# All projection products first in each step of the three dilations, the turns, scores and value products of the other tiles behind them

## The chip, the cores and the metric

The kernel runs on one core of one Trainium2 chip. The metric is the device time of one execution in microseconds (us); the lower, the better. The kernel before takes 2869.47 us (median of 3 runs, 2868.82 to 2869.72).

## The reference, cut to what matters

One encoder layer on a sequence of 2048 tokens with 1024 channels: a conditioned norm, a token mixer with two attentions, and a mixture of experts. The change is in the token mixer's first attention alone:

```python
DIL_PAIRS = ((128, 1), (512, 4), (2048, 16))      # window, dilation; 4 heads of 64 each
p = h @ w_in
qa, ka, va, qb, kb, vb, ga, gb = jnp.split(p, IN_SPLITS, axis=-1)
o_a = dilated_attention(rope(heads(qa, 12), positions), rope(heads(ka, 12), positions), heads(va, 12))
o_b = band_attention(rope(heads(qb, 8), ...), ..., SWA_WINDOW, SWA_BLOCK, sink_logits)
# band_attention, per tile of queries:
s = einsum(q, k) * dh ** -0.5          # each query sees the keys at most `window` away
e = exp(where(mask, s, NEG_INF) - m);  o = einsum(e, v) / sum(e)
```

## The kernel before

The attention stage goes through 128 tiles of 128 tokens (`STEPS`): eight passes of 16 tiles, each pass for two heads. The first 96 tiles (groups g = 0, 1, 2) belong to the three dilations, two passes each; the last 32 (g = 3) to the windowed attention with a sink, which holds two units of work per tile. Queries of g = 0 and 1 see 256 keys per tile, those of g = 2 see 128 (`KEYS`).

The loop is a software pipeline of four tiles. In step T, TensorE projects tile T (`gs[1]`, called g), turns the rotated queries and keys of tile T - 1 (`gs[2]`, g1), makes the scores of tile T - 2 (`gs[3]`, g2), and turns the probabilities and makes the value products of tile T - 3 (`gs[4]`, g3). `schedule` calls each engine's own `step` for T = 0 to 131, with Python constants, so the order on each engine is the order written in its `step`. The engines are held together by semaphores alone.

One projection (`project`, line 1824) is 24 matmuls into one bank: 8 slices k of the 1024 channels, three products each (high times high, high times low, low times high, because float32 values are split in two parts). TensorE's step before, for a dilated tile:

1. slices 0 to 3 (waits for the low part of the hidden tile from GpSimd, `h_lo_ready`)
2. in one step of eight, the small product of `late_sum` (line 1846), which has nothing to do with attention
3. the two turns of tile T - 1 into `bank[2]` (lines 1853, 1854; waits for `rot_done` from VectorE)
4. slices 4 and 5
5. the turns of the probabilities of tile T - 3 into `E_ps` (line 1872; waits for `exp_done` from ScalarE): four for 256 keys, two for 128
6. the scores of tile T - 2 into `S_ps` (line 1891; four matmuls; waits for `qk_ready` and `masked` from VectorE)
7. slices 6 and 7, whose last matmul raises `proj_done`
8. the value products of tile T - 3 into `O_ps` (line 1911; waits for `eT_ready` from ScalarE): eight for 256 keys, four for 128

VectorE's step: rotate tile T - 1 (lines 1374 to 1378), wait for `qkT_done`, copy the turned queries and keys out of `bank[2]` (lines 1432 and 1434; the second raises `qk_ready`), add one piece of `late_sum` (`late_add`, lines 1388 and 1390, in steps 0 to 63), in one step of eight `late_take`, then mask (1453), maximum (1458), negated maximum (1464) of tile T - 2, and copy the value products of tile T - 3 out (1474). The scores of tile T - 2 wait for `qk_ready` at T, which is raised by the copies of tile T - 1 in the same step: the keys of a tile's neighbours belong to its window.

ScalarE's step: the high part of hidden tile T + 1 (`raise_tile`, 908), a piece of the weights (915), the turned probabilities out of `E_ps` into `eT` (1013), the projection out of its bank (982 to 987), the exponentials of tile T - 2 (1022). GpSimd's step: the low part of hidden tile T + 1 (781), then the low part of the weight piece (788), which the next pass needs.

Of the kernel before, what the change touches and what calls it, by code (L numbers as in the profile page):

```python
# [16 lines left out]
P = 128  # L17
# [101 lines left out]
def body(nc, A, out, ctx):  # L119
# [293 lines left out]
    def units(g):  # L413
        return (0,) if g < 3 else (0, 1)
# [41 lines left out]
    def late_piece(T):  # L456
        return T if isinstance(T, int) and 0 <= T < LATE else None
# [824 lines left out]
    def _(dve):  # L1282
# [135 lines left out]
        def step(T, c, gs, loads):  # L1418
            g1, g2, g3 = gs[2], gs[3], gs[4]
            if second_pair(T) is not None:  # L1420
                share(second_pair(T), 1, o_row[c][1], esk[c][1])
            if g1 is not None:
                S = T - 1
                if g1 < 3:
                    rotary(S, g1)

                dve.wait_ge(sem("qkT_done"), S + 1)
                t = tile_of(S)
                q = qst[1 - c]
                tb = bank[2]  # L1430
                for pair in range(1 if g1 < 3 else 2):
                    nc.vector.tensor_copy(q[:, pair, :], tb[:, pair * P:(pair + 1) * P])
                if g1 < 3:
                    last = nc.vector.tensor_copy(kT_dil[:, ds(HD + t * P, P)], tb[:, P:2 * P])
                else:
                    nc.vector.tensor_copy(kT_swa[0:HD, ds(P + t * P, P)], tb[0:HD, 2 * P:3 * P])
                    last = nc.vector.tensor_copy(kT_swa[HD:P, ds(P + t * P, P)], tb[0:HD, 2 * P:3 * P])
                last.then_inc(sem("qk_ready"), 1)
            if late_piece(T) is not None:
                late_add(T)  # L1440
            if late_due(T, 3) is not None:
                late_take(late_due(T, 3))
            for u in (0, 1):
                if g2 is not None and u in units(g2):
                    S = T - 2
                    n = unit(g2, S, u)
                    dve.wait_ge(sem("s_done"), n + 1)
                    w = KEYS[g2]
                    e = e_sb[u][:, :, 0:w]
                    src, mk = S_ps[:, :, 0:w], mask_dil if g2 < 3 else mask_swa  # L1450
                    keys = slice(HD, HD + w) if g2 == 2 else slice(0, w)
                    m = mk[:, ds(mask_index(g2, tile_of(S)), 1), keys].broadcast_to([P, 2, w])
                    nc.vector.tensor_tensor(e, src, m, ALU.add).then_inc(sem("masked"), 1)
                    if g2 == 3 and u == 1 and gs[1] is not None:
                        rotary(T, 3)
                    dve.wait_ge(sem("masked"), n + 1)
                    wait(dve, sem("max_ready"), n)
                    nc.vector.tensor_reduce(mx[:], e, AX.X, ALU.max).then_inc(sem("maxed"), 1)
                    dve.wait_ge(sem("maxed"), n + 1)

                    wait(dve, sem(f"o_out{c}{u}"), 8 * (S - c) if u == 0 else 8 * (S - c) - 8 * SWA_T0)
                    negm = o_row[c][u][:, :, HD:HD + 1].rearrange("p h a -> p (h a)")
                    if g2 < 3:
                        nc.vector.tensor_scalar(negm, mx[:], -SCALE, None, ALU.mult).then_inc(sem("max_ready"), 1)
                    else:
                        head = ((S // TT) % 2) * 4 + 2 * u
                        nc.vector.scalar_tensor_tensor(negm, mx[:], -SCALE, nsink[:, ds(head, 2)], ALU.mult, ALU.min).then_inc(sem("nm_step"), 1)
                        dve.wait_ge(sem("nm_step"), n - SWA_T0 + 1)
                        nc.vector.tensor_tensor(snk[c][u][:], negm, sink_bc[:, ds(head, 2)], ALU.add).then_inc(sem("max_ready"), 1)  # L1469
                if g3 is not None and g3 < 3 and u == 0:  # L1470
                    n = unit(g3, T - 3, u)
                    dve.wait_ge(sem("pv_done"), n + 1)
                    src = O_ps[:, 0:P].rearrange("p (h m) -> p h m", h=2)
                    nc.vector.tensor_copy(o_row[1 - c][u][:, :, 0:HD], src).then_inc(sem("o_done"), 1)
                if g3 == 3 and u == 1:
                    share(unit(3, T - 3, 0), 0, o_row[1 - c][0], esk[1 - c][0])

            if gs[1] == 3 and g2 != 3:
                rotary(T, 3)
# [283 lines left out]
    def _(pe):  # L1763
# [56 lines left out]
        def project(T, c, g, ks):  # L1820
# [4 lines left out]
            if ks[-1] == KD - 1:  # L1825
                last.then_inc(sem("proj_done"), 1)

        def turn_output(n, u, scores):

            pe.wait_ge(sem("o_taken"), n - SWA_T0 + 1)  # L1830
            pe.wait_ge(sem("masked"), scores)
            pe.wait_ge(sem("o_done"), n - 1)
            nc.tensor.transpose(S_ps[:, u, O_COLS], o_turn[:], ident[:]).then_inc(sem("o_turned"), 1)

        def step(T, c, gs, loads):
            g, g1, g2, g3 = gs[1], gs[2], gs[3], gs[4]
            if g is not None:
                pe.wait_ge(sem("h_lo_ready"), 2 * T + 1)
                pe.wait_ge(sem("w_lo_ready"), TT * (T // TT) + TT)
                wait(pe, sem("proj_evicted"), T - 1)  # L1840
                project(T, c, g, (0, 1, 2, 3))
            if late_due(T, 2) is not None:
                i = late_due(T, 2)
                pe.wait_ge(sem("late_added"), KD * (i + 1))
# [4 lines left out]
            if g1 is not None:  # L1849
# [7 lines left out]
                    nc.tensor.transpose(tb[:, P:2 * P], qk_rot[:, P:2 * P], ident[:])  # L1857
                    last = nc.tensor.transpose(tb[0:HD, 2 * P:3 * P], qk_rot[:, 2 * P:2 * P + HD], ident[:])
                last.then_inc(sem("qkT_done"), 1)
            if g is not None:  # L1860
                pe.wait_ge(sem("h_lo_ready"), 2 * T + 2)
                project(T, c, g, (4, 5))
            two = (g2 == 3 or g3 == 3)
            for u in (0, 1):
                if g3 is not None and u in units(g3):
                    n = unit(g3, T - 3, u)
                    pe.wait_ge(sem("exp_done"), n + 1)
                    for h in range(2):
                        nj = KEYS[g3] // P
                        for j in range(nj):  # L1870
                            dst = E_ps[:, 0, (nj * h + j) * P:(nj * h + j + 1) * P] if g3 < 3 else E_ps[:, h, j * P:(j + 1) * P]
                            last = nc.tensor.transpose(dst, e_sb[u][:, h, j * P:(j + 1) * P], ident[:])  # L1872
                    last.then_inc(sem("eT_done"), 1)
                if g3 == 3 and u == 1:
                    turn_output(unit(3, T - 3, 0), 0, unit(3, min(T - 2, STEPS - 1), int(g2 is None)) + 1)
                if g2 is not None and u in units(g2):
# [15 lines left out]
                        else:  # L1892
                            last = nc.tensor.matmul(S_ps[:, h, 0:w], qst[c][at, u, :], kT_swa[at, ds(t * P, w)], start=True, stop=True)  # L1893
                    last.then_inc(sem("s_done"), 1)
                if g is not None:
                    if u == 0:
                        project(T, c, g, (6,) if two else (6, 7))
                    elif two:
                        project(T, c, g, (7,))
                if g3 is not None and u in units(g3):  # L1900
                    S = T - 3
                    n = unit(g3, S, u)
# [258 lines left out]
```

## Time and profile before

| | |
|---|---|
| Median of 3 runs | 2869.47 us (2868.82 to 2869.72) |
| Span of the profiled execution | 2865.6 us |
| Between the span and the median | 3.9 us |
| Attention, three dilations | about 90 to 714 us of the span |
| Attention with sink | about 714 to 1030 us |
| Branch gates, output projection, routing | about 1030 to 1870 us |
| Experts and the final norm | about 1870 us to the end |

The span goes from the first to the last instruction of one execution. The timeline lists instructions by their start, with the time that each took and, in square brackets, how long its engine stood idle before it and who released it. PE is TensorE's matmul side, PEld its weight loads, DVE is VectorE, ACT ScalarE, POOL GpSimd. "issue" as a releaser means that no semaphore was waited for. Matmuls are pipelined: the time of one (0.33 us) is longer than the distance to the next (0.17 us), so what a group of matmuls takes is read from start to start, not by adding durations.

### The profile page before, as it was taken

The numbers are of one execution on the slowest core, as the hardware profiler recorded it, in microseconds if no ns is written. First come the engines' busy times: TensorE is split into PE (matmuls) and PEld (weight loads), VectorE is DVE, ScalarE is ACT, GpSimd is POOL, SyncE is SP. The second block draws the span as 40 slices with busy tenths as digits, with TensorE's granted clock in tenths as the row PEclk, the third lists the DMA queues.
The fourth block names the chain that finished last, engine by engine and source line by source line (L and its number), as shares of the span: only waits on it lengthen the run. The fifth ranks groups of instructions, "written<-read, shape, count | busy, mean of one in ns | idle before, by whom it ended". The sixth has DMA issues, their size and how long they took to land.

```text
span 2865.6 us, 44996 instructions
## 1 busy us (share of the span) xinstructions
PE 2654.5 (93%) x14049; PEld 2197.1 (77%) x14051; DVE 1678.7 (59%) x2956; ACT 1510.4 (53%) x2813; POOL 917.6 (32%) x748
## 2 busy tenths in 40 slices
PE   4899999999999968999999799479999999999977
PEld 3888889999777747888887688358788888888853
DVE  6666777555777765454521344567765635375856
ACT  6555767676666643443431322146665635365856
POOL 4455556665222222444443111001111111111115
PEclk8999999999999988999999899689999999999989
DMA  6222222111000024344332544268987846486998
GB/s 257 58 65 67 65 63 66 28 31 29 23 21 14 14 69 139 119 146 135 130 108 80 203 152 164 80 250 329 351 294 264 307 146 234 146 303 245 384 390 340
DMA packets 191116, 451.94 MB, mean 158 GB/s; under 512 B 36111, under 2 KB 86327, under 8 KB 188941
## 3 DMA queue, kind: packets, MB, share of 16 engines
q1 hardware_dynamic: 171980, 389.46, 38.3%
q0 software_dynamic: 14400, 52.44, 5.0%
q10 hardware_dynamic: 4608, 8.39, 0.8%
q8 instruction: 75, 1.23, 0.2%
q14 instruction: 53, 0.43, 0.0%
HBM read 380.01 MB, written 70.21 MB: 157 GB/s over the span
## 4 chain that ended last, share of the span: by engine, by line
PE 73%; DVE 9%; issue 7%; DMA 6%; ACT 4%; SPq 1%; POOL 1%; DVEq 0%; ACTq 0%; POOLq 0%
PE bank L1824 16%; PE bank L2069 13%; PE bank L1953 6%; PE bank L1997 5%; DMA sb_w_in<-in_w_gate_up 4%; PE S_ps L2080 3%; PE E_ps L2080 3%; PE S_ps L1953 3%; PE E_ps L1953 3%; PE O_ps L1911 2%; PE E_ps L1872 2%; PE S_ps L1891 2%; PE S_ps L1893 2%; PE S_ps L1997 2%; PE O_ps L1964 1%
## 5 line engine op out<-in xcount | busy, mean ns | idle before, releaser
L781 POOL TENSOR_TENSOR sb_h_lo<-sb_hT,sb_h_hi 128x512 fp32r<-128x512 f32 x256 | 380.1, 1507 | 482.3 <-ACT sb_h_hi L908 482.3
L2069 PE MATMUL bank<-sb_gu,sb_x_hiT 128*128 (+1 forms) x1568 | 494.3, 397 | 11.9 <-DVE sb_x_loT L1696 9.0
L1824 PE MATMUL bank<-sb_w_hi,sb_h_hi 128*128 128x384 f32 x1024 | 381.9, 373 | 1.0 <-DVE sb_hT L1324 0.9
L2069 PEld LDWEIGHTS bank<-sb_gu,sb_x_hiT 128*128 128x128 f32 x1568 | 293.4, 189 | 74.8 <-issue 11.4
L1824 PE MATMUL bank<-sb_w_hi,sb_h_lo 128*128 128x384 f32 x1024 | 343.8, 336 | 0.0
L1824 PE MATMUL bank<-sb_w_lo,sb_h_hi 128*128 128x384 f32 x1024 | 343.3, 335 | 0.0
L1682 DVE TENSOR_TENSOR sb_gu<-sb_w_in,sb_gu 128x1024 f32 (+1 forms) x256 | 301.3, 1221 | 64.8 <-ACT sb_gu L1177 62.8
L826 POOL TENSOR_TENSOR sb_g_lo<-sb_g_raw,sb_g_hi 128x1408 fp32r<-128x1408 f32 x64 | 212.4, 3341 | 334.6 <-ACT sb_g_hi L1052 334.6
L1177 ACT ACTIVATE sb_gu<-sb_w_in 128x1024 f32 (+1 forms) x256 | 257.2, 1060 | 107.6 <-DMA sb_w_in<-in_w_gate_up 87.8
L2069 PE MATMUL bank<-sb_gu,sb_x_loT 128*128 (+1 forms) x784 | 307.6, 392 | 0.0
L1824 PEld LDWEIGHTS bank<-sb_w_hi,sb_h_hi 128*128 128x128 f32 x1024 | 192.5, 188 | 63.9 <-issue 58.9
L908 ACT ACTIVATE sb_h_hi<-sb_hT 128x512 fp32r<-128x512 f32 x256 | 210.0, 871 | 1.5 <-POOL sb_v_swa L811 1.5
L1824 PEld LDWEIGHTS bank<-sb_w_lo,sb_h_hi 128*128 128x128 f32 x1024 | 193.4, 189 | 0.0
L1824 PEld LDWEIGHTS bank<-sb_w_hi,sb_h_lo 128*128 128x128 f32 x1024 | 192.2, 188 | 0.0
L1022 ACT ACTIVATE sb_e_sb<-sb_e_sb,sb_o_row 128x256 f32<-128x256 f32 (+2 forms) x320 | 166.7, 526 | 45.4 <-DVE sb_snk L1469 43.1
L866 POOL COPY sb_gi<-sb_gather_idx 128x1 int32 (+1 forms) x51 | 15.7, 308 | 498.4 <-PE S_ps L2059 431.3
L2069 PEld LDWEIGHTS bank<-sb_gu,sb_x_loT 128*128 128x128 f32 x784 | 148.0, 189 | 33.3
L1013 ACT ACTIVATE sb_eT<-E_ps 128x512 f32<-128x512 f32 (+2 forms) x160 | 102.0, 637 | 100.4 <-PE E_ps L1872 100.3
L1691 DVE TENSOR_TENSOR sb_dn_lo<-sb_w_in,sb_dn_hi 128x1024 fp32r<-128x1024 f32 x128 | 150.0, 1221 | 6.7 <-ACT sb_dn_hi L1191 5.5
L876 POOL DMA_INDIRECT y_d<-sb_y_sb,sb_si x49 | 57.1, 1165 | 267.6 <-ACT sb_y_sb L1206 267.6
L1191 ACT ACTIVATE sb_dn_hi<-sb_w_in 128x1024 fp32r<-128x1024 f32 x128 | 131.1, 1068 | 17.5 <-DMA sb_w_in<-in_w_expert_down 17.2
L982 ACT ACTIVATE sb_qk_raw<-bank 128x256 f32<-128x256 f32 (+1 forms) x128 | 51.0, 399 | 158.9 <-PE bank L1824 158.9
(384 smaller groups left out, 5931.6 us busy)
## 6 DMA issues: line engine op xcount, KB each, us to landing
sb_w_in<-in_w_gate_up SPq DMA_DIRECT2D x256, 512.0 KB, 6.0
sb_w_in<-in_w_expert_down SPq DMA_DIRECT2D x128, 512.0 KB
sb_g_raw<-in_w_gb SPq DMA_DIRECT2D x64, 704.0 KB, 4.0
sb_late_w<-in_w_ada SPq DMA_DIRECT2D x64, 256.0 KB, 2.8
sb_yp<-y_d SPq DMA_DIRECT2D x16, 1024.0 KB, 26.0
sb_w_raw<-in_w_qkv SPq DMA_DIRECT2D x112, 96.0 KB, 2.0
sb_x_round<-in_x SPq DMA_DIRECT2D x4, 2048.0 KB, 17.8
sb_hT<-in_w_ada SPq DMA_DIRECT2D x4, 2048.0 KB, 18.0
```

The costliest lines, as they stand in the source:

```text
L781: nc.gpsimd.tensor_tensor(h_lo[c][:, ks], tile_src(g, T, ks), h_hi[c][:, ks].bitcast(F32), ALU.subtract).then_inc(sem("h_lo_ready"), 1)
L826: nc.gpsimd.tensor_tensor(g_lo[c][:, cols], g_raw[j][:], g_hi[c][:, cols].bitcast(F32), ALU.subtract).then_inc(sem("g_lo_ready"), 1)
L908: nc.scalar.activation(h_hi[c][:, ks], tile_src(g, T, ks), ACT.Copy).then_inc(sem("h_hi_ready"), 1)
L1022: last = nc.scalar.activation(e_sb[u][:, h, 0:w], e_sb[u][:, h, 0:w], ACT.Exp, bias=row[:, h, HD:HD + 1], scale=SCALE, accum_out=row[:, h, ...
L1177: nc.scalar.activation(gu[:, ds(gu_row(e, 0, k), 1), :], w_in[slot][:].rearrange("p (a n) -> p a n", a=1), ACT.Copy).then_inc(sem("gu_hi_r ...
L1682: nc.vector.tensor_tensor(gu[:, ds(gu_row(e, 1, k), 1), :], raw, gu[:, ds(gu_row(e, 0, k), 1), :].bitcast(F32), ALU.subtract).then_inc(sem ...
L1691: nc.vector.tensor_tensor(dn_lo[:, k, :], w_in[(KD + k) % RING][:], dn_hi[:, k, :].bitcast(F32), ALU.subtract).then_inc(sem("dn_lo_ready"), 1)
L1824: last = nc.tensor.matmul(bank[c][:, 0:PASS_COLS].rearrange("p (a m) -> p a m", a=1), x[c][:, k, :], w[:, ds(row + k, 1), :], start=(k == ...
L1953: nc.tensor.matmul(PS[4 * c + j][:].rearrange("p (a n) -> p a n", a=1), w[:, col:col + P], x[:, k:k + 1, :], start=(k == 0 and a == 0), st ...
L1997: last = nc.tensor.matmul(PS[2 * c + j][:], x[c][:, k, :], w[:, k, j * 512:(j + 1) * 512], start=(k == 0 and a == 0), stop=(k == KD - 1 an ...
L2069: last = nc.tensor.matmul(PS[j][:].rearrange("p (a n) -> p a n", a=1), x[:, k, :], gu[:, ds(gu_row(e, part, k), 1), j * DE:(j + 1) * DE], ...
L2080: last = nc.tensor.matmul(PS[4 + j][:], x[:, k, :], w[:, k, j * 512:(j + 1) * 512], start=(k == 0 and a == 0), stop=(k == KE - 1 and a == 2))
```

## The change

In the steps in which neither tile T - 2 nor tile T - 3 belongs to the sink attention (`two` is false: T = 0 to 97), TensorE's step is put in another order: all eight slices of the projection first; then the turns of the probabilities of T - 3 (moved into `turn_probs`); then, where it is due, the `late_sum` product; the two turns of T - 1; the scores of T - 2; the value products of T - 3. The steps with `two` keep their order. VectorE's `late_add` moves ahead of the wait for `qkT_done`, in all steps that have one. No instruction is added or removed.

```diff
@@ VectorE, step
                 if g1 < 3:
                     rotary(S, g1)
-
+            if late_piece(T) is not None:
+                late_add(T)
+            if g1 is not None:
                 dve.wait_ge(sem("qkT_done"), S + 1)
...
                 last.then_inc(sem("qk_ready"), 1)
-            if late_piece(T) is not None:
-                late_add(T)
@@ TensorE
+        def turn_probs(T, g, u):
+
+            pe.wait_ge(sem("exp_done"), unit(g, T - 3, u) + 1)
+            nj = KEYS[g] // P
+            for h in range(2):
+                for j in range(nj):
+                    dst = E_ps[:, 0, (nj * h + j) * P:(nj * h + j + 1) * P] if g < 3 else E_ps[:, h, j * P:(j + 1) * P]
+                    last = nc.tensor.transpose(dst, e_sb[u][:, h, j * P:(j + 1) * P], ident[:])
+            last.then_inc(sem("eT_done"), 1)
@@ TensorE, step
+            two = (g2 == 3 or g3 == 3)
             if g is not None:
...
                 project(T, c, g, (0, 1, 2, 3))
+                if not two:
+                    pe.wait_ge(sem("h_lo_ready"), 2 * T + 2)
+                    project(T, c, g, (4, 5, 6, 7))
+            if not two and g3 is not None:
+                turn_probs(T, g3, 0)
...
-            if g is not None:
+            if two and g is not None:
                 pe.wait_ge(sem("h_lo_ready"), 2 * T + 2)
                 project(T, c, g, (4, 5))
-            two = (g2 == 3 or g3 == 3)
             for u in (0, 1):
-                if g3 is not None and u in units(g3):
...
-                    last.then_inc(sem("eT_done"), 1)
+                if two and g3 is not None and u in units(g3):
+                    turn_probs(T, g3, u)
...
-                if g is not None:
-                    if u == 0:
-                        project(T, c, g, (6,) if two else (6, 7))
-                    elif two:
-                        project(T, c, g, (7,))
+                if two and g is not None:
+                    project(T, c, g, (6 + u,))
```

## Rows read from the trace of the kernel before

**Rows 1.** Stretches: length; PE, PEld, DVE, ACT, POOL busy (instructions); clock share; DMA; GB/s.

```profile
100.00:533.00 433.00, 431.62 (x2717) 386.11 (x2718) 303.33 (x717) 282.72 (x710) 242.24 (x192) 1.00 0.21 62
533.00:700.00 167.00, 166.93 (x1058) 156.57 (x1057) 87.07 (x294) 115.58 (x293) 106.03 (x89) 1.00 0.11 31
710.00:1000.00 290.00, 282.42 (x2017) 215.88 (x2016) 216.05 (x605) 174.64 (x509) 78.16 (x70) 1.00 0.07 18
1870.00:1960.00 90.00, 74.35 (x329) 60.41 (x330) 56.24 (x57) 48.34 (x60) 10.63 (x17) 0.89 0.72 265
```

**Rows 2.** Timeline, PE, one step with 256 keys: start, duration, line, out<-in.

```profile
484.91 0.42 PE L1824 MATMUL bank<-sb_w_hi,sb_h_hi 128*128 128x384 f32 x1
485.17 0.33 PE L1824 MATMUL bank<-sb_w_lo,sb_h_hi 128*128 128x384 f32 x1
...
486.90 0.34 PE L1824 MATMUL bank<-sb_w_hi,sb_h_lo 128*128 128x384 f32 x1
487.08 0.27 PE L1853 MATMUL bank<-sb_ident,sb_qk_rot 128*128 128x128 f32 x1
487.19 0.27 PE L1854 MATMUL bank<-sb_ident,sb_qk_rot 128*128 128x128 f32 x1
487.22 0.42 PE L1824 MATMUL bank<-sb_w_hi,sb_h_hi 128*128 128x384 f32 x1
...
488.35 0.60 PE L1872 MATMUL E_ps<-sb_ident,sb_e_sb 128*128 128x128 f32 x4
488.88 0.70 PE L1891 MATMUL S_ps<-sb_kT_dil,sb_qst 64*128 64x256 f32 x4
489.51 0.44 PE L1824 MATMUL bank<-sb_w_hi,sb_h_hi 128*128 128x384 f32 x1
...
490.66 1.00 PE L1911 MATMUL O_ps<-sb_v_dil,sb_eT 128*128 128x64 f32 x8
491.47 0.42 PE L1824 MATMUL bank<-sb_w_hi,sb_h_hi 128*128 128x384 f32 x1
```

**Rows 3.** Timeline, PEld, the weight load behind the scores of the step before.

```profile
482.95 0.19 PEld L1824 LDWEIGHTS bank<-sb_w_hi,sb_h_hi 128*128 128x128 f32 x1 [0.33 <-issue]
```

**Rows 4.** Timeline, DVE, ACT and POOL, in the step of rows 2.

```profile
486.14 2.14 ACT L908 ACTIVATE sb_h_hi<-sb_hT 128x512 fp32r<-128x512 f32 x2
487.34 3.51 POOL L781 TENSOR_TENSOR sb_h_lo<-sb_hT,sb_h_hi 128x512 fp32r<-128x512 f32 x2 [2.49 <-ACT sb_h_hi L908]
487.50 0.29 DVE L1432 COPY sb_qst<-bank 128x128 f32<-128x128 f32 x1 [0.87 <-PE bank L1854]
487.71 0.28 DVE L1434 COPY sb_kT_dil<-bank 128x128 f32<-128x128 f32 x1
488.98 0.60 ACT L1013 ACTIVATE sb_eT<-E_ps 128x512 f32<-128x512 f32 x1 [0.44 <-PE E_ps L1872]
489.63 0.69 DVE L1453 TENSOR_TENSOR sb_e_sb<-S_ps,sb_mask_dil 128x512 f32<-128x512 f32 x1 [0.18 <-PE S_ps L1891]
```

**Rows 5.** Timeline, a step of the sink attention: the scores wait for a copy.

```profile
908.31 0.28 DVE L1437 COPY sb_kT_swa<-bank 64x128 f32<-64x128 f32 x1
908.65 0.92 PE L1893 MATMUL S_ps<-sb_kT_swa,sb_qst 64*128 64x384 f32 x4 [0.25 <-DVE sb_kT_swa L1437]
```

**Rows 6.** Timeline, PE, the second turn in two following steps with 128 keys.

```profile
590.87 0.27 PE L1854 MATMUL bank<-sb_ident,sb_qk_rot 128*128 128x128 f32 x1
...
596.55 0.27 PE L1854 MATMUL bank<-sb_ident,sb_qk_rot 128*128 128x128 f32 x1
```

**Rows 7.** Timeline, DVE behind a late start: mask to the end of `late_add`.

```profile
423.75 0.67 DVE L1453 TENSOR_TENSOR sb_e_sb<-S_ps,sb_mask_dil 128x512 f32<-128x512 f32 x1
...
426.31 0.43 DVE L1378 TENSOR_TENSOR sb_qk_rot<-sb_qk_rot,sb_qk_tmp 128x256 f32<-128x256 f32 x1
...
427.67 2.01 DVE L1390 SCALAR_TENSOR_TENSOR sb_late_sum<-sb_late_w,sb_c_sil,sb_late_sum 128x512 f32<-128x512 f32 x1
```

**Rows 8.** Waits, 90 to 712 us: who for whom, us in total, times, longest.

```profile
PE bank L1853 <- DVE sb_qk_rot L1378: 3.9, 5, 1.2
```

More of the change, by code:

```diff
@@ L1859, in step @@
                 last.then_inc(sem("qkT_done"), 1)
-            if g is not None:
+            if two and g is not None:
                 pe.wait_ge(sem("h_lo_ready"), 2 * T + 2)
                 project(T, c, g, (4, 5))
-            two = (g2 == 3 or g3 == 3)
             for u in (0, 1):
-                if g3 is not None and u in units(g3):
[L1866 to L1872, printed above, removed]
-                    last.then_inc(sem("eT_done"), 1)
+                if two and g3 is not None and u in units(g3):
+                    turn_probs(T, g3, u)
                 if g3 == 3 and u == 1:
```

## The prediction

> **What bounds the kernel now.** I read three views in this order. First the busy times by stretch, at the dilated tiles, the only place where the change acts: TensorE is busy for 431.62 of 433 us and 166.93 of 167 us there, at a clock share of 1.00, which is the 2.4 GHz level, while VectorE has 303.33 us (70%), ScalarE 65% and GpSimd 56% of the first stretch [rows 1]. So the time of this stage is the length of TensorE's own sequence, and an edit is worth what it does to that sequence. Next the waits: TensorE waits for the rotation at the turns five times in the whole stage, 3.9 us together [rows 8]; no other semaphore wait of it is of that size. Third the timeline of one step, from start to start, because a pipelined matmul's duration says nothing of what it costs.
>
> The step of 256 keys goes from 484.91 to 491.47, 6.56 us [rows 2]. Its parts: the first 12 projections 2.17; the two turns 0.14 until the next group starts; 6 projections 1.13; four probability turns 0.53; scores 0.63; 6 projections 1.15; eight value products 0.81. Inside a group a projection costs (486.90 - 485.17) / 10 = 0.173 us and a turn 0.11 [rows 2]. A group of projections starts slowly: its second matmul comes 0.26 us (487.22 to 487.48, as 484.91 to 485.17) after its first, so a restart costs some 0.09 us. A step of 128 keys takes 596.55 - 590.87 = 5.68 us [rows 6].
>
> **What the change removes.** Two of the three projection groups of a step disappear into the first. The 24 projections then cost 2.17 + 12 x 0.173 = 4.25 us, against 2.17 + 1.13 + 1.15 = 4.45: 0.20 us are saved per step. Between the probability turns and the scores the row shape changes (128 rows to 64), and 0.53 - 4 x 0.11 = 0.09 us are lost there now; behind that place there will be an idle engine, so this loss falls into the new wait and I count it as saved too. The change of shape behind the scores stays (0.63 us where four matmuls at a turn's distance would be 0.44); only the follower differs, value products and no longer a projection. No row of before shows value products straight behind scores of this shape, so I bound it: 0.63 as behind the scores now, 0.53 as at the other change of shape [rows 2]. I take 0.63, since the load that waits has the same full shape.
>
> **What it adds.** One wait. The scores of tile T - 2 wait for `qk_ready` at T, which VectorE raises after it has copied the two turns of the same step. Now 4 + 2 projections and the probability turns, 488.88 - 487.19 = 1.69 us, lie between the second turn and the scores and hide the copies. In the new order nothing lies between them: TensorE's queue is in order, so scores, value products and the whole next projection stand behind that wait. Its length from rows: the second turn starts at 487.19, the first copy at 487.50, the second copy runs from 487.71 to 487.99 [rows 2, 4]; from the end of such a copy to the scores that waited for it the sink stage shows 908.65 - 908.59 = 0.06 us [rows 5]. Together 0.31 + 0.21 + 0.28 + 0.06 = 0.86 us. The two copies are VectorE's and it stands idle for 0.87 us ahead of them [rows 4], so nothing of this can be had earlier.
>
> **The new step of 256 keys**: 4.25 (projection) + 0.44 (four probability turns) + 0.11 (first turn to second) + 0.86 (second turn to scores) + 0.63 (scores) + 0.81 (value products) = 7.10 us, against 6.56: 0.54 us more. With 128 keys the parts that differ are the same ones (two restarts, the shape change, the copies), so 5.68 becomes 6.22.
>
> **What could be late next, and is not.** The probabilities: ScalarE starts its copy 0.63 us after the first probability turn and needs 0.60 [rows 2, 4]; the value products follow that turn 0.44 + 0.11 + 0.86 + 0.63 = 2.04 us later, so this wait stays covered by 0.8 us. The hidden tiles: ScalarE raises the next-but-one tile 3.8 us after the scores (those stood a step earlier, 488.88 - 6.56 = 482.32; the raising starts at 486.14), GpSimd begins 1.20 later and ends 3.51 later, that is 8.5 us after the scores; the projection that needs it starts 0.63 + 0.81 + 7.10 = 8.54 us after them, and its second half 2 us later still. It is just enough; the weight piece behind it (it matters once in 16 steps) may cost up to half a microsecond, five times. VectorE: it rotates and now runs `late_add` ahead of the copies. From mask to the end of the rotation 426.31 + 0.43 - 423.75 = 2.99 us, the mask starts 489.63 - 488.88 = 0.75 after the scores, and the longest `late_add` shown is 2.01 [rows 2, 4, 7]: 5.75 us after the scores VectorE is ready, and the copies are due 0.63 + 0.81 + 4.25 + 0.44 + 0.11 + 0.31 = 6.55 after them. A margin of 0.8 us in the 62 steps that have it; in the other place it delayed the mask, but TensorE did not wait for that. The two steps in which `late_take` also multiplies by a gain keep some half a microsecond of wait, at the turns before and at the copies after: nothing either way. SP's queue: its stores follow the value products and its loads run a step or more ahead; no load gets nearer to its use.
>
> **The sum.** 96 steps have scores behind a turn in the new order (T = 2 to 97): 96 x 0.54 = 51.8 us. From this go the waits for the rotation in the first steps, 3.9 less the two gain steps' 1.1 [rows 8], 2.8 us, since the turns then come 2.1 us later. Step 97 turns a sink tile with two copies more, +0.5. So +49 us on the profiled span, 2865.6 to some 2915; with the 3.9 us around the span, the median goes from 2869.5 to **2918 us**.
>
> **Bounds.** Downward: the cheap handover to the value products, 96 x 0.10 = 10 us, and no restart cost behind the wait, 96 x 0.06 = 6 us: 2902. Upward: VectorE 0.3 us late in the 62 steps with `late_add`, 19 us, and 3 us of weight pieces: 2940.
>
> **A rule weighed against a row.** The weight load behind the scores waits 0.33 us for nothing that a semaphore shows [rows 3]; it starts when the scores are through. The Trainium skill, TensorE: Matmul & The Clock Gate, Step-by-step: what each phase is for, says that the engine pulls a weight load ahead of matmuls in flight if their row groups do not conflict or the load goes to the background buffer. By that rule the value products' loads could run under the scores; the row speaks against it for this shape, and I go by the row. By the rule the sum would be 2886 us (worked out below), by the row 2918.
>
> **The rivals.**
>
> *The copies cost less than the restarts* (faster). If TensorE got from the second turn to the scores in 0.32 us or less, the change would break even (0.86 - 0.54); if the wait were wholly hidden (0.11), it would gain 0.75 - 0.54 = 0.21 us a step, 20 us: 2849. For it: the restarts and the shape change are real, 0.29 us a step. Against it: VectorE's first copy alone starts 0.31 us after the second turn [rows 2, 4], and the wait is on the second. 4%.
>
> *The new order does not bind* (no change, 2869): the stage would have to be bound by something other than TensorE's sequence, or the gain and the wait cancel. Against it: 99.7% busy [rows 1]. 3%.
>
> *VectorE becomes the late one* (slower still): `late_add` now stands ahead of the copies. From 0.8 us of delay on it is paid in full; one microsecond more than the rows show, 62 x 0.2 to 0.5, gives 2930 to 2950. 5%.
>
> *The value products' load is hidden* under the scores, as a load between two projections is: 96 x 0.33 = 32 us less than my sum, 2886, which is still slower than before. The row of the load speaks against it [rows 3]. 3%. (The Trainium skill's rule cited above is the one that would bring this about.)
>
> *The clock falls*. A stretch in which TensorE is busy for 83% has a clock share of 0.89, one with 97% has 1.00 [rows 1]. The new stage would be busy for about 92%, with waits of 0.5 us, which is nearer to the sink stage. If it fell to 0.9, some 650 us would grow by a tenth: 2980. 2%.
>
> **Chances.** The forecast has 83%. Its range with both bounds is 2902 to 2940, and that holds the time 8 times in 10 with part of the late VectorE. A measurement of this kernel tells 0.2% (6 us) from no change. Faster by more than that 4%, within it 3%, slower by more 93%.
>
> **What would show it.** Right: projections in unbroken groups of 24 over 4.25 us; 0.86 us from the second turn to the scores, and a wait of the scores for `sb_kT_dil` in all 96 steps; steps of 7.1 and 6.2 us; the sink stage as it was. Wrong: scores that start within 0.4 us of the second turn, a step below 6.56 us, value products less than 0.6 us behind the scores, copies that start later than 0.31 us after the turns, or a clock share under 1.00.

## The result, and the profile after

| | before | after |
|---|---|---|
| Median | 2869.47 us (2867.24 to 2870.88, 5 runs) | 2928.05 us (2927.06 to 2928.97, 5 runs) |
| Ratio after to before | | 1.0204, 95% interval 1.0191 to 1.0216 |
| Span of the profiled execution | 2865.6 us | 2926.7 us |
| Step of 256 keys | 6.56 us | 7.20 us |
| Step of 128 keys | 5.68 us | 6.33 us |

The change makes the kernel 2.0% slower, 58.6 us by the medians. The forecast was 2918 us, slower, in a range of 2902 to 2940.

First the busy times by stretch after the change: start and end, length, then busy us (instructions) of PE, PEld, DVE, ACT and POOL, the clock share, the DMA share, GB/s. They answer to [rows 1].

```profile
100.00:575.00 475.00, 437.22 (x2734) 390.35 (x2735) 264.38 (x720) 282.73 (x711) 222.41 (x195) 1.00 0.20 57
575.00:755.00 180.00, 163.73 (x1026) 152.63 (x1027) 82.14 (x288) 112.17 (x285) 100.63 (x85) 1.00 0.11 27
```

TensorE was busy for 99.7% of the dilated tiles [rows 1]; now it is busy for 437.22 of 475 us (92%) and 163.73 of 180 us (91%), at the same clock share of 1.00, the 2.4 GHz level. The holes are new, the work is not. TensorE's waits between 90 and 780 us say what they are (engine, tile, line, releaser: total us, times, longest); they answer to [rows 8], and these are all:

```profile
PE S_ps L1899 <- DVE sb_kT_dil L1436: 55.6, 95, 1.0
PE S_ps L1899 <- DVE sb_kT_swa L1439: 1.1, 1, 1.1
PE bank L1869 <- DVE sb_qk_rot L1378: 0.2, 1, 0.2
```

Ninety-five times the scores wait for the second copy of VectorE, 55.6 us together, and in step 97, which turns a tile of the sink attention, they wait once more, for 1.1 us; the wait for the rotation at the turns is all but gone (0.2 us, once, where it was 3.9). The timeline of a step of 256 keys after the change, TensorE's matmuls with VectorE's operations that matter and the one weight load that waits, to be laid beside [rows 2] to [rows 4]:

```profile
503.72 0.42 PE L1824 MATMUL bank<-sb_w_hi,sb_h_hi 128*128 128x384 f32 x1
...
505.85 0.75 DVE L1390 SCALAR_TENSOR_TENSOR sb_late_sum<-sb_late_w,sb_c_sil,sb_late_sum 128x512 f32<-128x512 f32 x1
...
507.98 0.60 PE L1835 MATMUL E_ps<-sb_ident,sb_e_sb 128*128 128x128 f32 x4
508.41 0.27 PE L1869 MATMUL bank<-sb_ident,sb_qk_rot 128*128 128x128 f32 x1
508.52 0.27 PE L1870 MATMUL bank<-sb_ident,sb_qk_rot 128*128 128x128 f32 x1
508.83 0.29 DVE L1434 COPY sb_qst<-bank 128x128 f32<-128x128 f32 x1 [2.23 <-PE bank L1870]
509.04 0.28 DVE L1436 COPY sb_kT_dil<-bank 128x128 f32<-128x128 f32 x1
...
509.38 0.70 PE L1899 MATMUL S_ps<-sb_kT_dil,sb_qst 64*128 64x256 f32 x4 [0.58 <-DVE sb_kT_dil L1436]
510.01 0.97 PEld L1916 LDWEIGHTS O_ps<-sb_v_dil,sb_eT 128*128 128x128 f32 x8 [0.33 <-issue]
510.01 1.10 PE L1916 MATMUL O_ps<-sb_v_dil,sb_eT 128*128 128x64 f32 x8
510.92 0.42 PE L1824 MATMUL bank<-sb_w_hi,sb_h_hi 128*128 128x384 f32 x1
```

Read from start to start: projection 4.26 us, probability turns 0.43, first turn to second 0.11, second turn to scores 0.86, scores 0.63, value products 0.91; sum 7.20. The value products and the next projection wait for no semaphore here and start behind the scores all the same: the order is kept, so the wait is paid by all of them. The step of 128 keys goes the same way: from scores to scores it is 650.87 - 644.53 = 6.34 us here (6.32 to 6.35 in nearly all), and the scores again start 0.85 us behind the second turn:

```profile
644.53 0.49 PE L1899 MATMUL S_ps<-sb_kT_dil,sb_qst 64*128 64x128 f32 x4 [0.58 <-DVE sb_kT_dil L1436]
644.95 0.66 PE L1916 MATMUL O_ps<-sb_v_dil,sb_eT 128*128 128x64 f32 x4
645.42 0.42 PE L1824 MATMUL bank<-sb_w_hi,sb_h_hi 128*128 128x384 f32 x1
...
650.02 0.27 PE L1870 MATMUL bank<-sb_ident,sb_qk_rot 128*128 128x128 f32 x1
650.87 0.49 PE L1899 MATMUL S_ps<-sb_kT_dil,sb_qst 64*128 64x128 f32 x4 [0.58 <-DVE sb_kT_dil L1436]
```

### The profile page after: what moved, and what is told of

It reads as the page before. It is cut to its first block, busy times and chain, and to the rows that moved or that the text cites. A ratio compares the mean times of both kernels' runs of the same rounds, so it can differ in the third digit from the quotient of the medians.

```text
span 2926.7 us, 44996 instructions
## 1 busy us (share of the span) xinstructions
PE 2659.9 (91%) x14049; PEld 2199.4 (75%) x14051; DVE 1639.9 (56%) x2956; ACT 1508.3 (52%) x2813; POOL 889.5 (30%) x748
## 4 chain that ended last, share of the span: by engine, by line
PE 74%; DVE 9%; DMA 6%; issue 6%; ACT 3%; SPq 1%; POOL 1%; ACTq 0%; DVEq 0%; POOLq 0%
PE bank L1824 15%; PE bank L2074 14%; PE bank L1958 6%; PE bank L2002 4%; PE S_ps L2085 4%; PE E_ps L2085 4%; PE O_ps L1916 3%; PE S_ps L1958 3%; PE E_ps L1958 3%; DMA sb_w_in<-in_w_gate_up 2%; PE S_ps L1899 2%; PE E_ps L1835 2%; PE S_ps L1901 2%; DMA sb_w_in<-in_w_expert_down 2%; PE S_ps L2002 2%
## 5 line engine op out<-in xcount | busy, mean ns | idle before, releaser
L781 POOL TENSOR_TENSOR sb_h_lo<-sb_hT,sb_h_hi 128x512 fp32r<-128x512 f32 x256 | 360.4, 1430 | 564.7 <-ACT sb_h_hi L908 564.7
L1824 PE MATMUL bank<-sb_w_hi,sb_h_hi 128*128 128x384 f32 x1024 | 363.3, 355 | 0.9 <-DVE sb_hT L1324 0.9
L1682 DVE TENSOR_TENSOR sb_gu<-sb_w_in,sb_gu 128x1024 f32 (+1 forms) x256 | 301.0, 1221 | 57.4 <-ACT sb_gu L1177 55.2
L1434 DVE COPY sb_qst<-bank 128x128 f32<-128x128 f32 x160 | 43.3, 287 | 241.3 <-PE bank L1870 238.0
```

Of the source, the lines that this page charges most:

```text
L781: nc.gpsimd.tensor_tensor(h_lo[c][:, ks], tile_src(g, T, ks), h_hi[c][:, ks].bitcast(F32), ALU.subtract).then_inc(sem("h_lo_ready"), 1)
L1682: nc.vector.tensor_tensor(gu[:, ds(gu_row(e, 1, k), 1), :], raw, gu[:, ds(gu_row(e, 0, k), 1), :].bitcast(F32), ALU.subtract).then_inc(sem ...
L1824: last = nc.tensor.matmul(bank[c][:, 0:PASS_COLS].rearrange("p (a m) -> p a m", a=1), x[c][:, k, :], w[:, ds(row + k, 1), :], start=(k == ...
```

## The experiments

The theory: TensorE's queue is in order, the copies between the turns and the scores of the same step have nothing left that covers them, and the whole loss is that. The rivals: `late_add`, which now stands ahead of the copies, makes VectorE late; or the bunching itself costs something, in the handovers between shapes, whatever the wait. The baseline of each ratio is the kernel before, run beside it.

### The two parts of the change, each alone (e1, e2)

e1 is the kernel before with only `late_add` ahead of the wait for `qkT_done`; e2 is the kernel after with `late_add` put back behind the copies.

```diff
@@ e1, against before (e2 is the reverse of it, against after)
+            if late_piece(T) is not None:
+                late_add(T)
             if g1 is not None:
                 dve.wait_ge(sem("qkT_done"), S + 1)
...
                 last.then_inc(sem("qk_ready"), 1)
-            if late_piece(T) is not None:
-                late_add(T)
```

> VectorE's half of the change alone: late_add ahead of the copies, TensorE's order as before. My theory (the exposed copies cost the time): TensorE still has 1.69 us of work between the second turn and the scores, which covers 0.86 us of copies even if late_add makes them start some 0.6 us later; 2869 us, at most 2880 where a long late_add reaches past the scores. Rival (late_add ahead of the copies is what makes the change slow): about 2928.

> TensorE's half of the change alone: the new order, with late_add behind the copies as before. My theory: all of the loss is here, 2928 us, within 5; VectorE has room on either side of the copies. Rival (late_add is what makes it slow): about 2870.

e1: 2867.48 us, ratio 0.9995 (0.9985 to 1.0004). e2: 2927.79 us, ratio 1.0201 (1.0184 to 1.0218), as slow as the whole change. Of TensorE's waits in e2, that of the scores:

```profile
PE S_ps L1898 <- DVE sb_kT_dil L1433: 55.2, 95, 0.6
```

The same wait, as often and as long (55.2 and 55.6 us), without `late_add` in the way. So all of the loss lies in TensorE's order, and the place of `late_add` is worth nothing that can be measured, in either order. The rival of the late VectorE falls.

### The order without the wait (e3, e4)

The scores of g = 2 use keys of their own tile alone, and those were copied a step earlier: there the wait can be loosened by one step with nothing else changed (e3). For 256 keys the window reaches into the next tile. e4 moves it: the scores of g = 0 and 1 read the keys one tile back, so that the wait can be loosened there too, but for the first tile of each pass; other keys are scored, in the same number.

```diff
@@ e3, against after
-                        pe.wait_ge(sem("qk_ready"), T)
+                        pe.wait_ge(sem("qk_ready"), T - 1 if g2 == 2 else T)
@@ e4, against after
-                        pe.wait_ge(sem("qk_ready"), T)
+                        pe.wait_ge(sem("qk_ready"), T - 1 if g2 == 2 or (g2 < 2 and tile_of(S) > 0) else T)
...
-... kT_dil[at, ds(t * P + (HD if g2 == 2 else 0), w)] ...
+... kT_dil[at, ds(HD + t * P if g2 == 2 else max(t - 1, 0) * P, w)] ...
```

> The changed kernel, but in the 32 steps whose scores see 128 keys they wait for the copies of the step before, not of the same step: these scores read their own tile's keys alone, so nothing is left out. My theory: from the second turn to the scores 0.2 us in place of 0.86, so those steps fall from 6.33 to about 5.68 us and the total by 32 x 0.65 = 21 us, to 2907; steps of 256 keys stay at 7.20. Rival (the bunch itself is slow, by the weight loads at its changes of shape): 6.33 and 2928 stay.

> The same with 256 keys: their scores read a window of keys that lies one tile further back, so that they too wait for the copies of the step before; the first tile of each pass keeps its window and its wait. The scores of the first two dilations are thus those of other keys, their cost is the same. My theory: 7.20 falls to 4.25 + 0.44 + 0.11 + 0.2 + 0.63 + 0.91 = 6.54 us in nearly all steps, and the total to about 2928 - 92 x 0.65 = 2868, that is to the kernel before: two restarts of the projection saved, one slow start of the value products added, little left. Rival (the bunch itself is slow): above 2900.

e3: 2906.27 us, ratio 1.0124 (1.0107 to 1.0141), as the theory had it. Its timeline, steps of 128 keys:

```profile
674.61 0.38 PE L1835 MATMUL E_ps<-sb_ident,sb_e_sb 128*128 128x128 f32 x2
...
674.93 0.27 PE L1870 MATMUL bank<-sb_ident,sb_qk_rot 128*128 128x128 f32 x1
675.13 0.49 PE L1899 MATMUL S_ps<-sb_kT_dil,sb_qst 64*128 64x128 f32 x4
...
680.27 0.38 PE L1835 MATMUL E_ps<-sb_ident,sb_e_sb 128*128 128x128 f32 x2
```

The scores start 0.20 us behind the second turn instead of 0.85, and the step takes 680.27 - 674.61 = 5.66 us instead of 6.33: 0.67 us less for 0.65 us of wait. The steps of 256 keys, which still wait, stay at 7.20.

e4: 2851.02 us, ratio 0.9932 (0.9916 to 0.9949). This missed the expected 2868 by 17 us, on the fast side. Its timeline, one step of TensorE's matmuls:

```profile
500.56 0.60 PE L1835 MATMUL E_ps<-sb_ident,sb_e_sb 128*128 128x128 f32 x4
500.99 0.27 PE L1869 MATMUL bank<-sb_ident,sb_qk_rot 128*128 128x128 f32 x1
501.10 0.27 PE L1870 MATMUL bank<-sb_ident,sb_qk_rot 128*128 128x128 f32 x1
501.30 0.70 PE L1899 MATMUL S_ps<-sb_kT_dil,sb_qst 64*128 64x256 f32 x4
501.93 1.10 PE L1916 MATMUL O_ps<-sb_v_dil,sb_eT 128*128 128x64 f32 x8
502.85 0.42 PE L1824 MATMUL bank<-sb_w_hi,sb_h_hi 128*128 128x384 f32 x1
...
507.12 0.60 PE L1835 MATMUL E_ps<-sb_ident,sb_e_sb 128*128 128x128 f32 x4
```

The step is 507.12 - 500.56 = 6.56 us, that of the kernel before to a hundredth. So the stage behaved as expected, and the 17 us are not in it. From the first scores of the sink to the end e4 takes 2138.2 us in its trace and the kernel after 2156.1: that is where they are, in the experts. Other scores give other token rows and another routing, and the costliest groups of e4's page list one expert block less (48 scatters of a block's result; 49 in the kernels before and after):

```profile
L876 POOL DMA_INDIRECT y_d<-sb_y_sb,sb_si x48 | 56.3, 1174 | 258.9 <-ACT sb_y_sb L1206 258.9
```

Two such scatters of e4 follow each other 1958.58 - 1940.76 = 17.82 us apart, which is what one block costs there. What e4 says of the order is read from its steps, and its median is no measure of it.

The second rival falls with e3 and e4, and with it the hope behind the bunching: without the wait the bunched step is exactly as long as the spread one. Where the two saved restarts went can be counted against [rows 2]: the projection takes 4.27 instead of 4.45 (0.18 saved); the four probability turns, the two turns and the step to the scores take 0.43 + 0.11 + 0.20 = 0.74 instead of 0.53 + 0.14 = 0.67 (0.07 given back); the value products take 0.92 instead of 0.81 (0.11 given back). The change of shape ahead of the scores costs some 0.1 us in both. What is given back at the turns was never lost: in the kernel before, the projection behind them starts only 0.03 us after the second turn, and its second matmul stands 487.48 - 487.19 = 0.29 us behind that turn, where a turn and a product at their usual distances make 0.11 + 0.173 = 0.28. So that restart cost 0.01 us and not 0.09.

### Covering the wait (e5, e6)

e5 puts the two turns ahead of the probability turns, so that those lie between the turns and the scores. e6 goes further: six slices of the projection, the turns, two slices, then probability turns, scores and value products.

```diff
@@ e5, against after
-            if not two and g3 is not None:
-                turn_probs(T, g3, 0)
...
+            if not two and g3 is not None:
+                turn_probs(T, g3, 0)
             if two and g is not None:
@@ e6, against e5
-                    project(T, c, g, (4, 5, 6, 7))
+                    project(T, c, g, (4, 5))
...
+            if not two and g is not None:
+                project(T, c, g, (6, 7))
             if not two and g3 is not None:
                 turn_probs(T, g3, 0)
```

> The changed kernel with the two turns of queries and keys ahead of the probability turns, so that these (0.44 us with 256 keys, 0.22 with 128) lie beside the copies. My theory: from the second turn to the scores it stays 0.86 us, but the probability turns are inside; steps of 6.76 and 6.11 us in place of 7.20 and 6.33, the total 62 x 0.44 + 32 x 0.22 = 34 us less, 2894. Rival (what is paid is not the copies but the bunch): 2928.

> Six slices of the projection, the two turns, the last two slices over the copies, then probability turns, scores and value products in one bunch: one group of projections less than before, the copies covered by 1.69 us as before. By the terms as measured so far: 3.21 + 0.14 + 1.13 + 0.53 + 0.63 + 0.91 = 6.55 us a step with 256 keys, the same as before, since the slow start that the projection had behind the scores is now that of the value products: 2867 us, within 5. Rival (each group of projections less saves 0.09 to 0.11 us): 2859.

e5: 2891.74 us, ratio 1.0083 (1.0068 to 1.0098). Steps of 6.77 and 6.10 us: four probability turns (0.43 us) hide 0.43 us of the wait, two hide 0.23. That is the theory's arithmetic, met to 3 us. In its trace the scores again start 0.85 us behind the second turn (497.33 to 498.18), now with the four probability turns inside.

e6: 2878.24 us, ratio 1.0031 (1.0019 to 1.0043), 11 us above what was expected. The copies are covered, and another wait has come up in its place (TensorE's matmuls and load, and ScalarE's copy):

```profile
452.23 0.60 PE L1835 MATMUL E_ps<-sb_ident,sb_e_sb 128*128 128x128 f32 x4
452.76 0.70 PE L1901 MATMUL S_ps<-sb_kT_dil,sb_qst 64*128 64x256 f32 x4
...
452.87 0.60 ACT L1013 ACTIVATE sb_eT<-E_ps 128x512 f32<-128x512 f32 x1 [0.99 <-PE E_ps L1835]
...
453.52 0.97 PEld L1918 LDWEIGHTS O_ps<-sb_v_dil,sb_eT 128*128 128x128 f32 x8 [0.46 <-ACT sb_eT L1013]
...
458.93 0.60 PE L1835 MATMUL E_ps<-sb_ident,sb_e_sb 128*128 128x128 f32 x4
```

The value products need the turned probabilities, and those come 453.52 - 452.23 = 1.29 us behind the first probability turn: ScalarE starts its copy 0.64 us after that turn and takes 0.60. Turns and scores fill 0.53 + 0.63 = 1.16 us of it. In the kernel before, two slices of the projection (1.15 us) stand between scores and value products besides: 490.66 - 488.35 = 2.31 us, which hide the 1.29 with 1.02 to spare [rows 2]. The step takes 458.93 - 452.23 = 6.70 us. I had counted the copies and not the second round trip through another engine, which the same bunching uncovers.

### The price of the shape change: scores over all rows (e7, e8, e10, e11)

The one cost that both orders share is the change from 128 rows to 64 and back. These kernels make the scores over all 128 rows: each head's queries stand in a slot of their own (`qst[c][:, h, :]`), whose other half is zero and is written once, and VectorE copies the turned queries in two halves. e10 and e11 do so for g = 2 alone (the scores of g = 0 and 1 read `qst[c][at, h, :]` and `kT_dil[at, ...]`, 64 rows); e10 has the zeros in the place of e7 and `late_add` ahead of the copies as in e1, e11 has `late_add` where it was and the zeros in VectorE's step 8.

```diff
@@ e7, against before; e8, against e6: GpSimd, ahead of the first step
+        for c in range(2):
+            ch(nc.gpsimd.memset(qst[c][:], 0.0))
...
-                for pair in range(1 if g1 < 3 else 2):
-                    nc.vector.tensor_copy(q[:, pair, :], tb[:, pair * P:(pair + 1) * P])
+                for pair in range(2):
+                    if g1 < 3:
+                        at = slice(pair * HD, (pair + 1) * HD)
+                        nc.vector.tensor_copy(q[at, pair, :], tb[at, 0:P])
...
-... matmul(S_ps[:, h, 0:w], qst[c][at, 0, :], kT_dil[at, ds(...)], ...)
+... matmul(S_ps[:, h, 0:w], qst[c][:, h, :], kT_dil[:, ds(...)], ...)
@@ e11, against before: as e7, but the zeros by VectorE in its step
+            if T == 8:
+                for q in qst:
+                    nc.vector.memset(q[HD:P, 0, :], 0.0)
+                    nc.vector.memset(q[0:HD, 1, :], 0.0)
```

> The order before, but the scores of the dilations as matmuls over all 128 rows: the queries of one head stand in a 128 x 128 tile whose other 64 rows are zero (set once), copied as two halves (VectorE 0.2 us more, covered). If it is the change of the row shape that costs 0.09 us ahead of the scores and 0.19 behind them: 6.56 falls to 6.28, the total by 96 x 0.28 = 27 us, to 2842. Rival (any change from projections to float32 matmuls costs that): 2869.

> Both: full rows for the scores, and six slices, turns, two slices, then the bunch. With one shape all through, the value products behind the scores should start at once, as behind a projection: 3.21 + 0.14 + 1.13 + 0.44 + 0.44 + 0.81 = 6.17 us a step with 256 keys, the total 2869 - 96 x 0.39 = 2832 us. If the slow start of the value products is not due to the shape: 6.27 and 2842, no better than full rows alone.

e7: 2869.52 us, ratio 1.0003 (0.9994 to 1.0012), no gain where 27 us were hoped for. The timeline of its step of 256 keys, and of one of 128:

```profile
486.04 0.60 PE L1878 MATMUL E_ps<-sb_ident,sb_e_sb 128*128 128x128 f32 x4
486.47 1.03 PE L1897 MATMUL S_ps<-sb_kT_dil,sb_qst 128*128 128x256 f32 x4
487.15 0.52 PE L1830 MATMUL bank<-sb_w_hi,sb_h_hi 128*128 128x384 f32 x1
487.51 0.34 PE L1830 MATMUL bank<-sb_w_lo,sb_h_hi 128*128 128x384 f32 x1
...
589.41 0.61 PE L1897 MATMUL S_ps<-sb_kT_dil,sb_qst 128*128 128x128 f32 x4
589.77 0.42 PE L1830 MATMUL bank<-sb_w_hi,sb_h_hi 128*128 128x384 f32 x1
```

The probability turns hand over in 0.43 us instead of 0.53, and no load waits behind the scores any more. But the scores of 256 keys now take 0.68 us instead of 0.63, and the first projection behind them 0.36 instead of 0.28: the two heads, in different halves of the rows, had run beside each other and now stand in a line. The sum is 1.47 against 1.44 us. With 128 keys it goes the other way, 0.36 us for the scores against 0.42, and the step takes 5.53 us instead of 5.68.

The single matmuls, which the timeline puts together as x4, show why. In the kernel before the four start at 488.875, 488.881, 489.195 and 489.201: always two 0.006 us apart, and the next two 0.32 us later (0.21 with 128 keys); the trace does not say which head one belongs to. In e7 each starts 0.216 us behind the one before it (0.111 with 128 keys). So a pair costs 0.32 instead of 0.43 us with 256 keys, and 0.21 instead of 0.22 with 128, where next to nothing is left to set against the change of shape. The Trainium skill, TensorE: Matmul & The Clock Gate, The mechanism, says that matmuls in different row groups overlap. These traces agree, and show that for 128 keys the change of shape costs more than the overlap gives.

e8: 2883.14 us, ratio 1.0047 (1.0034 to 1.0061), a miss of 41 to 51 us. Its steps take 6.67 and 5.80 us, and the value products wait for the turned probabilities again, 1.28 us behind the first probability turn:

```profile
454.16 0.60 PE L1841 MATMUL E_ps<-sb_ident,sb_e_sb 128*128 128x128 f32 x4
...
455.44 0.97 PEld L1924 LDWEIGHTS O_ps<-sb_v_dil,sb_eT 128*128 128x128 f32 x8 [0.22 <-ACT sb_eT L1015]
```

The faster handover to the scores only brought the value products nearer to the same round trip of 1.29 us.

So full rows are worth 0.15 us in a step of 128 keys and nothing in one of 256; e10 takes them for 128 keys alone.

> The order of the kernel before, with late_add ahead of the copies. For g = 2 alone (128 keys) the scores are made over all 128 rows, each head's queries in a slot of their own whose other half is zero (filled once); g = 0 and 1 keep two heads of 64 rows. With full rows for all groups the step of 128 keys took 5.53 us instead of 5.68 and the step of 256 keys 6.59 instead of 6.56. If those steps are independent of each other: 6.56 and 5.53, 32 x 0.15 = 4.8 us less than before, 2864 to 2865 us. Rival: VectorE's third copy, or the change of shape between the groups, takes this back, and it stays within 1 us of 2868.

e10: 2868.47 us, ratio 1.0001 (0.9992 to 1.0010). Its steps are 6.56 and 5.53 us as foretold, and the time did not move. Its timeline, GpSimd, VectorE and TensorE at the start of the stage and the first scores of the sink:

```profile
88.97 2.54 POOL L781 TENSOR_TENSOR sb_h_lo<-sb_hT,sb_h_hi 128x512 fp32r<-128x512 f32 x2 [0.17 <-ACT sb_h_hi L910]
89.01 1.38 DVE L1377 SCALAR_TENSOR_TENSOR sb_qk_tmp<-sb_qk_raw,sb_sin_t 128x128 f32<-128x128 f32 x1
90.31 1.35 DVE L1378 TENSOR_TENSOR sb_qk_tmp<-sb_qk_raw,sb_sin_t 128x128 f32<-128x128 f32 x1
...
92.44 0.33 PE L1859 MATMUL bank<-sb_ident,sb_qk_rot 128*128 128x128 f32 x1 [2.98 <-DVE sb_qk_rot L1380]
...
102.34 0.70 PE L1897 MATMUL S_ps<-sb_kT_dil,sb_qst 64*128 64x256 f32 x4 [1.00 <-DVE sb_kT_dil L1442]
...
709.43 0.92 PE L1899 MATMUL S_ps<-sb_kT_swa,sb_qst 64*128 64x384 f32 x4
```

From the first scores to the first of the sink e10 takes 709.43 - 102.34 = 607.09 us and the kernel before 712.14 - 99.27 = 612.87 in its trace. These 5.78 us are the 4.8 of the shorter steps and about 1 more, since with `late_add` ahead of the copies two waits of 0.55 us for the rotation are gone. But e10 starts 3.07 us later, which takes back more than half, and from the first scores of the sink to the end its trace is 2.3 us longer than that of the kernel before (2155.7 against 2153.4). Nothing was changed there, and over the kernels with the same scores that stretch varies from 2153.4 to 2157.9 us, so the 2.7 us that are left of the gain can't be told from it. In e10's first step two operations of the rotation ran beside GpSimd's work and took 1.38 and 1.35 us (0.28 each in the kernel before, where only the rotation's last operation, 1.37 us, was caught so), TensorE stood idle for 2.98 us (1.24 before), and in the stretch behind that its clock share fell (columns as in the first fence behind the result):

```profile
92.00:96.00 4.00, 3.56 (x13) 3.56 (x14) 1.83 (x5) 0.00 (x0) 0.10 (x1) 0.59 0.31 90
```

0.59 is the mean between 92 and 96 us; from 93.00 to 95.88 us the products start 0.32 us apart and not 0.17, and the share between 93.0 and 95.8 is 0.50, the 1.2 GHz level. e7, with the zeros in the same place and `late_add` in its old one, has the same idle time of 2.98 us and first scores at 101.71 us, 2.4 later than before, which takes up most of its 2.9 us of shorter steps (32 x 0.15 less 64 x 0.03). e11 moves the zeros.

> The kernel before, order and late_add untouched, with full rows for the scores of g = 2 alone, as in e10, but the zero halves of the queries are written by VectorE in step 8 and no longer by GpSimd ahead of the first step. In the profile of e10 the steps took 6.56 and 5.53 us as foretold and the dilated stage was 5.8 us shorter from the first scores to the first of the sink, but the first scores came 3.1 us later: VectorE's first rotation ran beside GpSimd (1.38 and 1.35 us for what takes 0.28), TensorE stood idle for 2.98 us at the turns and then ran 12 products at the 1.2 GHz level. If the moved zeros caused that: the start is as before and the gain stays, 32 x 0.15 = 4.8 us, 2863 us, ratio 0.998. Rival: the late start is no matter of the zeros, or the gain is given back behind the stage, and the time stays within 1.5 us of before.

e11: 2863.60 us, ratio 0.9986 (0.9977 to 0.9995), the one kernel here with the same scores that is faster than the kernel before by more than its interval, by 0.14%. Its timeline, matmuls:

```profile
90.63 0.33 PE L1861 MATMUL bank<-sb_ident,sb_qk_rot 128*128 128x128 f32 x1 [1.24 <-DVE sb_qk_rot L1378]
...
97.92 0.70 PE L1899 MATMUL S_ps<-sb_kT_dil,sb_qst 64*128 64x256 f32 x4
...
583.44 0.61 PE L1899 MATMUL S_ps<-sb_kT_dil,sb_qst 128*128 128x128 f32 x4
...
588.97 0.61 PE L1899 MATMUL S_ps<-sb_kT_dil,sb_qst 128*128 128x128 f32 x4
...
705.84 0.92 PE L1901 MATMUL S_ps<-sb_kT_swa,sb_qst 64*128 64x384 f32 x4
```

The wait at the first turns is 1.24 us as in the kernel before, the step of 128 keys takes 588.97 - 583.44 = 5.53 us, and from the first scores to the first of the sink it is 607.92 us, 4.95 less than before; 32 x 0.15 = 4.8 were expected.

## Why the prediction was right, point by point

**The bound.** Right. The stage was TensorE's own sequence, so the step's growth shows in full: 64 x 0.64 + 32 x 0.65 = 61.8 us, less the 3.7 of waits for the rotation that are gone, and 0.5 more for the longer wait of step 97, is 58.6. The medians differ by 58.6, and from the first scores to the first of the sink the two traces differ by 671.47 - 612.87 = 58.60 us.

**The wait that was added.** Right to a hundredth: 0.86 us from the second turn to the scores, and 508.52 to 509.38 measured. e3 and e4 show that taking this wait away gives back the whole loss, e5 that what is put into it is hidden one for one. Both are shown, not argued.

**The projection in one group.** Right: 4.25 reckoned, 4.26 measured. The price of a restart, put at 0.09 us, is not: behind the two turns it was 0.01 (see e4), and behind the scores it is passed on, as the next point says. The sum did not rest on that price, since it is added up from whole groups; the argument that the restarts are a gain to be had did.

**The value products: the term that was mis-sized.** The sum took 0.81 us for them, as behind a projection [rows 2]; behind the scores they take 0.91, and with 128 keys 0.47 instead of 0.36. The handover from the scores was put rightly at 0.63, though not for the reason given: four score matmuls over all rows would not take 0.44 us with 256 keys, since e7 shows them 0.216 apart. What I missed is that the group behind the scores starts slowly: in the kernel before that was the projection (0.28 us to its second matmul), I took its restart off as saved, and it had only passed to the next in line. In single matmuls, the second value product starts 0.16 us behind the first and not 0.055, and all the others keep their distance. 96 x 0.10 = 9.6 us, and 49 + 9.6 = 58.6 is the difference measured. So the miss of 10 us is this term, but for 0.9 us of waits (next point) and roundings that cancel.

**What I counted at nothing.** `late_add` ahead of the copies: right (e1, e2), and with a wider margin than reckoned. VectorE stands idle for 2.23 us ahead of the first copy in most steps (1.55 in the two gain steps), where I had left 0.8; the longest `late_add` shown, 2.01 us, came from beside GpSimd, and in its new place it takes 0.75 in all steps but two at the start. No wait of the projection for the hidden tiles came up, nor for the weight pieces, so nothing that the upper bound was made of came up. Of the waits for the rotation 3.7 us went and not 2.8: those of the two gain steps, which I had left standing, are gone too.

**The rivals.** *The copies cost less than the restarts*: no, 0.86 us against the 0.32 from which it would have paid. *The order does not bind*: no. *VectorE late*: no, e2 has the same wait without it. *The value products' load hidden under the scores*: no, it waits 0.33 us for nothing that a semaphore shows, as in [rows 3], so the rule of the Trainium skill cited there (TensorE: Matmul & The Clock Gate, Step-by-step: what each phase is for) does not bring its gain for this shape. With full rows (e7) no load waits behind the scores, and still the step of 256 keys is no shorter; that of 128 keys is, by 0.15 us. *The clock falls*: no, 1.00 at a busy share of 91 to 92%.

**The range** held the time, near its middle, but that was in part luck: its room upward was meant for a late VectorE and for the weight pieces, which did not come, and the value products, which it had only as a gain, used 10 us of it.

**The experiments' own misses.** e4 was 17 us too fast because one expert block fell away with the changed scores. e6 and e8 were too slow because the second latency, turn to `eT` to value products, which I had worked out for the forecast's order, was not worked out again for theirs. e7 was too slow because I had counted the load's wait behind the 64-row scores as a loss that full rows end; with 256 keys the overlap of the two heads pays for it, and with 128 keys the gain was there but the late start took it.

## What to carry to other kernels

On an in-order engine that bounds the stage, the work between a producer and the consumer that comes back through another engine is what hides the round trip. Gathering like with like saved nothing here (without the wait the bunched step took 6.56 us, as the spread one, e4), and it uncovers every round trip at once: 0.86 us by way of VectorE's two copies, 1.29 by way of ScalarE's one. Before such a change, list each pair that goes through another engine, with its latency and the work that now stands between. And a slow start belongs to a place in the order: taking away the group that shows it hands it to the next one.

## What the runs showed of the hardware that I had not expected

- Two heads of 64 rows in different halves of the rows run beside each other: two of their matmuls start 0.006 us apart, and such a pair takes 0.32 us with 256 keys, where the two one after the other take 0.43 on full rows (e7). With 128 keys a pair takes 0.21 against 0.22, and as the change of shape comes on top, full rows are the quicker there: 0.36 us for the scores against 0.42.
- Some operations of VectorE are held up by the GpSimd operation that runs when they start: `late_add` takes 0.75 us alone and up to 2.01 beside GpSimd [rows 7]. In the kernel before, in all 55 cases between 90 and 690 us in which GpSimd was at work at its start, it ended 0.55 us behind that operation: 0.24 us to go made it 0.79, 0.98 made it 1.53, 1.46 made it 2.01. An operation of the rotation took 0.28 us where it started first, and 1.38 where it started 0.04 behind GpSimd (e10).
- One idle time of 2.98 us at the start of the stage was followed by a stretch at a clock share of 0.50, the 1.2 GHz level. It was seen in two kernels that fill zeros on GpSimd ahead of the first step (e7, e10), and not where half as many are written by VectorE in step 8 (e11) or none at all. In e8, with the same zeros and the other order, the rotation was as slow (1.39 and 1.34 us), the longest idle time was 2.0 us and the share stayed at 1.00; why 0.6 us more on GpSimd moves the two engines onto each other was not taken further.
